# Products with the identity in four places of layer 0's second half

## The chip, the cores and the metric

The kernel runs on one core of a Trainium2 chip. The metric is the device time of one execution in microseconds (us). The core has five engines, each with an instruction queue of its own: TensorE (PE, matrix products; PEld is its weight load), VectorE (DVE), ScalarE (ACT), GpSimd (POOL) and SyncE (SP, which issues most DMAs). They meet through semaphores. PE's clock is granted at one of two levels, 1.2 or 2.4 GHz; the profile gives the granted share, 0.5 or 1.0.

## What is computed

A backbone of two layers on 256 latent and 256 context tokens of width 1024. Each layer has an attention half and a second half with a grouped mixture of 16 experts. Cut to what matters here (layer 0; tokens are the 256 + 256 rows together):

```python
x  = x + g1 * (y @ w_out[l])                     # end of the attention half
h  = _modulate(_rms(x, ffn_norm_g[l]), sh2, sc2)  # second half begins
scores = sigmoid(tokens @ router_w)               # route
...                                               # best group of 4, best 2 experts in it, weights
for e in range(N_EXPERTS):
    he = silu(t @ w_gate[e]) * (t @ w_up[e])
    y = y + gates[:, e:e + 1] * (he @ w_down[e])
x = x + g2 * yf                                   # combine
```

## The kernel before

All tensors are f32. The residual stream lies transposed in `x_t` (128 partitions x 8 blocks x 512 tokens), PE writes to eight PSUM banks, and each engine runs its own hand-written sequence; `wait_ge` on semaphores sets the order between engines, and within an engine the order is that of the program.

Layer 0's second half on PE runs so:

- `project_out` (product at L589): 8 output blocks of 8 products each, 128x128 weights against 512 columns.
- `added_sums` (L456): one product with a matrix of ones sums the squares over the partitions. ScalarE takes the root (L873), VectorE the reciprocal (L1168) and the scaling of each of the 8 blocks (L1172), ScalarE adds the shift (L883) and releases block k to PE.
- `route` (L623): the router's logits, for 4 tiles of tokens 8 products each, 16 moving columns. The first tile takes block k as it is released. Then 32 transposes (L632, `turn`) of the normalised rows to token order, evicted by ScalarE (L961). Meanwhile ScalarE takes the sigmoid and VectorE picks the experts (about 30 small operations, L1299 to L1325) and releases `mask_ready`.
- `sort_rows`: small bf16 products (L661 to L673) count each pair's rank; from these VectorE makes one-hot matrices (L1380, L1381), and PE sorts the rows with them (L692, 256 columns each), evicted by ScalarE (L973), which raises `sort_out`. The small product L684 makes the table of where GpSimd finds each chunk.
- `experts`: GpSimd copies a chunk of 32 sorted rows into a window (L1088), VectorE passes it on (L1421, `hc_ready`), and PE forms gate and up (L716) and down (L728) per chunk. Weights come through a ring of 9 slots; SP refills expert e's slots (L331) only when the last chunk of that expert is through PE. Each chunk's rows go to DRAM (`y_rows`).
- `combine`: when all rows are stored, GpSimd gathers them back by indirect DMA, ScalarE and VectorE scale and sum each of 4 tiles (L1011, L1526, which raises `y_summed`), PE transposes the tile (L801, 8 transposes), VectorE adds it to `x_t` (L1520), ScalarE squares it (L869) and PE sums the squares (L462).

Layer 1 follows with its projection (L489), attention, the second half of the same build for 2 tiles, and the output.

Of the kernel before, what the change touches and what calls it, by code (L numbers as in the profile page):

```python
# [27 lines left out]
KD = D // P  # L28
# [104 lines left out]
def backbone(nc, x, c, ctx_in, c_ctx, ada_w, ada_b, attn_norm_g, ffn_norm_g, w_in, qn_global, kn_global,  # L133
             qn_local, kn_local, sink_logit, w_out, router_w, router_b, w_gate, w_up, w_down, table, out):
    with ExitStack() as stack:
        def sb(name, shape, dt=F32):
            return stack.enter_context(nc.sbuf_tensor(name, shape, dt))
# [9 lines left out]
        x_t = sb("x_t", [P, KD, 512])  # L147
# [22 lines left out]
        bank = [stack.enter_context(nc.psum_tensor(f"bank{i}", [P, 512], F32)) for i in range(8)]  # L170
        y_rows = nc.dram_tensor("y_rows", [ROWS + CHUNK, D], F32, kind="Internal").ap()

        ident = cst[:, C_ID:C_ID + P]
# [230 lines left out]
        def _(pe):  # L404
            mm = nc.tensor.matmul
# [30 lines left out]
            def ada_turn(n):  # L436

                pe.wait_ge(parts_ready, n + 1)
                if 0 < n < 4:
                    pe.wait_ge(ada_summed, n)  # L440
                for m in range(4):
                    last = turn(ada_bank(n)[:, P * m:P * m + P], parts[:, P * m:P * m + P], ident)
                last.then_inc(ada_turned, 1)

            def first_sums():

                for k in range(KD):
                    pe.wait_ge(sq_ready, k + 1)
                    last = mm(bank[0][:, :], ones[:, :], sq[k % 2], start=(k == 0), stop=(k == KD - 1))
                    last.then_inc(sums_done if k == KD - 1 else sq_used, 1)  # L450

            def added_sums(l):

                width = P * TOK_TILES[l]
                pe.wait_ge(sq_added, (KD - 1) * (l + 1))
                mm(bank[0][:, 0:width], ones[:, :], rstd[:, 0:width], start=True, stop=True).then_inc(sums_done, 1)  # L456

            def tile_sums(tt):

                pe.wait_ge(tile_squared, tt + 1)  # L460
                for k in range(KD):
                    last = mm(bank[0][:, P * tt:P * tt + P], ones[:, :], tile_sq[tt][:, k, :],  # L462
                              start=(k == 0), stop=(k == KD - 1))
                if tt == TOK_TILES[0] - 1:
                    last.then_inc(sums_done, 1)
# [114 lines left out]
            def project_out(l):  # L580
                nt = TOK_TILES[l]
                pe.wait_ge(y_evac, sum(UNITS[:l + 1]) // 4)
                for m in range(KD):
                    if m >= 2:
                        pe.wait_ge(xw_ready, KD * l + m - 1)
                    for k in range(KD):
                        if m == 0:
                            pe.wait_ge(wout_in[k // 4], 16 * (l + 1))
                        last = mm(bank[4 + m % 2][:, 0:P * nt], wout[k // 4][:, k % 4, P * m:P * m + P],  # L589
                                  y_t[:, k, 0:P * nt], start=(k == 0), stop=(k == KD - 1))  # L590
                    last.then_inc(wo_mm, 1)
# [17 lines left out]
            def spread_columns(o, cols, signal):  # L609

                for i in range(4):
                    last = mm(o[:, P * i:P * i + P], cols[:, i:i + 1].to_broadcast([P, P]), ident,
                              start=(i == 0), stop=(i == 3))
                last.then_inc(signal, 1)
# [38 lines left out]
            def sort_rows():  # L653


                nt = TOK_TILES[0]
                pe.wait_ge(mask_ready, 1)
                mask = mask_b[:, 0:NE * nt].rearrange("p (t e) -> p t e", t=nt)
                for tt in range(nt):
                    o = bank[6][:, NE * tt:NE * tt + NE]  # L660
                    mm(o, upper_b[:, :], mask[:, tt, :], start=True, stop=False)  # L661
                    mm(o, ones_b[:, :], less_b[:, 0, tt, :], start=False, stop=False)
                    last = mm(o, ones_b[:, :], less_b[:, 1, tt, :], start=False, stop=True)
                last.then_inc(rank_mm, 1)
                for tt in range(nt):
                    for t2 in range(tt + 1):
                        mm(bank[7][:, NE * tt:NE * tt + NE], ones_b[:, :], mask[:, t2, :],
                           start=(t2 == 0), stop=(t2 == tt))
                    for s in range(2):
                        mm(bank[7][:, 64 + NE * tt:64 + NE * tt + NE], ones_b[:, :], less_b[:, s, tt, :],  # L670
                           start=(s == 0), stop=(s == 1))
                    for t2 in range(tt + 1):
                        last = mm(bank[7][:, 2 * 64 + NE * tt:2 * 64 + NE * tt + NE],  # L673
                                  upper_b[:, :] if t2 == tt else ones_b[:, :], mask[:, t2, :],
                                  start=(t2 == 0), stop=(t2 == tt))
                last.then_inc(base_mm, 1)

                pe.wait_ge(tok_ready, 2 * nt)
                for tt in range(nt):
                    pe.wait_ge(hot_ready, tt + 1)  # L680
                    if tt == nt - 1:
                        pe.wait_ge(table_ready, 1)
                        for t2 in range(nt):
                            last = mm(bank[6][0:1, P * t2:P * t2 + P], table_cols[:, t2:t2 + 1], ident,  # L684
                                      start=True, stop=True)
                        last.then_inc(table_mm, 1)
                    for half in range(2):
                        i = 2 * tt + half
                        if i >= 3:
                            pe.wait_ge(sort_out, i - 2)  # L690
                        for k in range(4 * half, 4 * half + 4):
                            last = mm(bank[2 * (i % 3) + k % 4 // 2][:, 256 * (k % 2):256 * (k % 2) + 256],  # L692
                                      tokm[:, tt, P * k:P * k + P], tile_hot[tt % 2], start=True, stop=True)
                        last.then_inc(sort_mm, 1)

            def experts(l):
                nt = TOK_TILES[l]

                def pick_rows(n):

                    pe.wait_ge(picks_ready, n + 1)
                    for tt in range(nt):
                        for q in range(4):
                            last = mm(bank[5][CHUNK * q:CHUNK * q + CHUNK, 0:256], picks[:, tt, :],  # L704
                                      tokm[:, tt, 256 * q:256 * q + 256], start=(tt == 0), stop=(tt == nt - 1))
                    last.then_inc(rows_mm, 1)
# [66 lines left out]
                pe.wait_ge(route_ready, l + 1)  # L773
                if LEAST[l] > 1:
                    pe.wait_ge(sort_out, 2 * nt)
                else:
                    pe.wait_ge(pos_ready, l + 1)
                    pe.wait_ge(tok_ready, 2 * sum(TOK_TILES[:l + 1]))
                    pe.wait_ge(g2_ready, 1)
                    pick_rows(0)  # L780
                    spread_columns(bank[6], pos, place_mm)
                    pe.wait_ge(share_ready, 1)
# [10 lines left out]
            def combine(l):  # L793
                nt = TOK_TILES[l]
                tb = sum(TOK_TILES[:l])
                for tt in range(nt):
                    pe.wait_ge(y_summed, tb + tt + 1)
                    if tt >= 2:
                        pe.wait_ge(xc_ready, tb + tt - 1)
                    for k in range(KD):  # L800
                        last = turn(bank[1 + 2 * (tt % 2) + k // 4][:, P * (k % 4):P * (k % 4) + P],  # L801
                                    tokm[:, tt, P * k:P * k + P], ident)
                    last.then_inc(c_turned, 1)
                    if l == 0 and tt >= 2:
                        tile_sums(tt - 2)
                if l == 0:
                    tile_sums(nt - 2)
                    tile_sums(nt - 1)
# [18 lines left out]
            for l in range(DEPTH):  # L827
                if l == 0:
                    first_sums()
                    for u in range(4):  # L830
                        ada_unit(u)
                        ada_turn(u)
                else:
                    pe.wait_ge(cst_in, 32)
                qkv(l)
                attention(l)
                project_out(l)
                added_sums(l)
                if l == 0:
                    pe.wait_ge(small_in, 32)  # L840
                route(l)
                experts(l)
                if l == 0:
                    combine(l)
# [759 lines left out]
```

## Time and profile before

| | before |
|---|---|
| median of 3 runs | 1114.2 us (1113.58 to 1119.62) |
| the profiled execution | 1118.5 us, of which 1116.8 us span |
| PE busy | 944.6 us (85%) |
| DVE, ACT, POOL busy | 432.9, 299.9, 114.9 us |
| mean granted clock of PE | 0.933 |

Times in the rows below are microseconds from the start of the span. L716 is line 716 of the kernel. A row of the order of time (the timeline) has start, duration, engine, line, operation, output and inputs, how many instructions are merged into it, and in square brackets how long the engine was idle before it and what ended that. The duration of a merged row of PE reaches to the modelled end of its last product, some 0.2 to 0.4 us behind the moment at which the next one can follow.

### The profile page before, as it was taken

Reading aid. Unit: us, or ns where it says so; the run is one execution under the profiler, and the core shown is the slowest. Engines: PE = TensorE matmul, PEld = TensorE weight load, DVE = VectorE, ACT = ScalarE, POOL = GpSimd, SP = SyncE. Lnnn points to the kernel's source line nnn. Section 1 sums busy time; section 2 is a strip of 40 time slices with the busy share of each in tenths; the row PEclk is TensorE's granted clock in tenths of the full one; section 3 lists DMA queues with packets and bytes.
Section 4 is the critical chain, followed back from the end, with each engine's and each line's share of the span. In section 5 each row is a group of like instructions: output and inputs, shape, how many; then the busy total and the mean of one; then the engine's idle time right before and its main releaser. Section 6 shows DMA issues by size and latency. Waiting matters only on the chain. (4 is left out here: it accounts for less than half of the span.)

```text
span 1116.8 us, 24536 instructions
## 1 busy us (share of the span) xinstructions
PE 944.6 (85%) x9667; PEld 569.5 (51%) x9668; DVE 432.9 (39%) x1189; ACT 299.9 (27%) x678; POOL 114.9 (10%) x242
## 2 busy tenths in 40 slices
PE   4699999898996979999998926998988786766997
PEld 3244555443444845555555515686567553433554
DVE  1446666567124611111111107486833531322343
ACT  3322245455013411111111105225733220111121
POOL 0000000000000023333433440000000000000000
PEclk9899999999896789999999968999998898888999
DMA  8994079698503008999899987006033299999961
GB/s 322 426 384 141 1 304 414 252 358 357 223 0 151 1 6 347 417 417 419 339 419 419 418 340 288 1 1 246 1 151 151 97 428 430 428 428 430 427 265 38
DMA packets 33041, 298.26 MB, mean 267 GB/s; under 512 B 9008, under 2 KB 10432, under 8 KB 16096
## 3 DMA queue, kind: packets, MB, share of 16 engines
q1 hardware_dynamic: 23264, 286.14, 62.3%
q0 software_dynamic: 8016, 11.21, 3.1%
q8 instruction: 33, 0.54, 0.2%
q10 hardware_dynamic: 1712, 0.23, 0.1%
q14 instruction: 16, 0.13, 0.0%
HBM read 289.51 MB, written 15.86 MB: 273 GB/s over the span
## 5 line engine op out<-in xcount | busy, mean ns | idle before, releaser
L716 PE MATMUL bank<-ring,rows_buf 128*32 128x256 f32 x4160 | 255.2, 400 | 70.8 <-DMA ring<-in_w_up_dram 35.5
L716 PEld LDWEIGHTS bank<-ring,rows_buf 128*32 128x32 f32 x4160 | 146.8, 115 | 176.7 <-issue 69.4
L489 PE MATMUL bank<-rows_buf,ring 128*128 128x512 f32 (+1 forms) x320 | 118.1, 524 | 12.5 <-ACT rows_buf L883 6.5
L728 PE MATMUL bank<-ring,rows_buf 128*32 128x256 f32 x2080 | 125.1, 380 | 1.0 <-ACT work L993 1.0
L1088 POOL COPY rows_buf<-rows_buf x176 | 71.1, 404 | 312.7 <-issue 260.8
L489 PEld LDWEIGHTS bank<-rows_buf,ring 128*128 128x128 f32 x320 | 62.5, 196 | 60.9 <-issue 46.9
L728 PEld LDWEIGHTS bank<-ring,rows_buf 128*32 128x32 f32 x2080 | 68.4, 110 | 46.4 <-issue 7.6
L589 PE MATMUL bank<-rows_buf,ring 128*128 128x512 f32 (+1 forms) x256 | 85.8, 498 | 1.0 <-DVE rows_buf L1226 1.0
L1182 DVE RECIPROCAL work<-work 128x512 f32<-128x512 f32 (+1 forms) x20 | 54.3, 2713 | 59.3 <-ACT work L893 59.3
L1427 DVE TENSOR_TENSOR rows_buf<-work,bank 128x128 f32<-128x128 f32 x42 | 12.1, 288 | 165.0 <-ACT work L987 165.0
L1204 DVE TENSOR_REDUCE rows_buf<-bank 128x1 f32<-128x512 f32 (+1 forms) x96 | 57.4, 598 | 44.7 <-PE bank L530 22.8
L589 PEld LDWEIGHTS bank<-rows_buf,ring 128*128 128x128 f32 x256 | 49.5, 194 | 37.7 <-issue 31.8
L943 ACT ACTIVATE rows_buf<-bank 128x512 f32<-128x512 f32 (+1 forms) x96 | 50.0, 522 | 59.8 <-PE bank L542 38.0
L1475 DVE TENSOR_TENSOR rows_buf<-rows_buf,bank 128x128 f32<-128x128 f32 x23 | 6.6, 288 | 137.8 <-ACT rows_buf L987 137.8
L932 ACT ACTIVATE ring<-bank,rows_buf 128x512 f32<-128x512 f32 (+1 forms) x96 | 58.3, 608 | 6.3 <-DVE rows_buf L1209 4.8
L542 PE MATMUL bank<-rows_buf,ring 128*128 128x128 f32 x320 | 49.1, 281 | 11.8 <-DVE ring L1219 10.5
L987 ACT ACTIVATE rows_buf<-bank 128x128 f32<-128x128 f32 x23 | 6.4, 278 | 193.1 <-PE bank L716 193.1
L542 PEld LDWEIGHTS bank<-rows_buf,ring 128*128 128x128 f32 x320 | 34.7, 141 | 33.2 <-DVE ring L1219 28.0
L530 PE MATMUL bank<-ring 64*128 64x128 f32 (+3 forms) x144 | 47.0, 434 | 1.8 <-DMA work<-ring 1.8
L530 PE MATMUL bank<-work,ring 64*128 64x128 f32 (+3 forms) x144 | 47.1, 434 | 0.0
L559 PE MATMUL bank<-rows_buf,ring 128*64 128x256 f32 x320 | 41.5, 399 | 4.1 <-ACT rows_buf L943 3.7
L987 ACT ACTIVATE work<-bank 128x128 f32<-128x128 f32 x42 | 11.7, 278 | 123.3 <-PE bank L716 123.3
(215 smaller groups left out, 1071.8 us busy)
## 6 DMA issues: line engine op xcount, KB each, us to landing
ring<-in_w_gate_dram SPq DMA_DIRECT2D x32, 2048.0 KB, 13.8
ring<-in_w_up_dram SPq DMA_DIRECT2D x32, 2048.0 KB, 18.5
ring<-in_w_down_dram SPq DMA_DIRECT2D x32, 2048.0 KB, 17.3
ring<-in_ada_w_dram SPq DMA_DIRECT2D x24, 2048.0 KB, 10.4
ring<-in_w_in_dram SPq DMA_DIRECT2D x8, 1536.0 KB, 24.5
y_rows<-in_table_dram SPq DMA_DIRECT2D x1, 8704.0 KB, 58.6
ring<-in_w_out_dram SPq DMA_DIRECT2D x4, 2048.0 KB, 10.6
y_rows<-work POOLq DMA_DIRECT2D x42, 128.0 KB, 10.4
```

Of the source, the lines that this page charges most:

```text
L489: last = mm(bank[1 + i % 2][:, 0:widths[i]], qk_weights(i, k), h_t[:, k, 0:widths[i]], start=(k == 0), stop=(k == KD - 1))
L530: last = mm(o[:, c0:c1], q_t, k_t[:, c0:c1], start=True, stop=(c0, c1) != masked)
L542: last = turn(bank[4 + n % 2][:, P * q:P * q + P], probs[:, n % 4, P * q:P * q + P], ident)
L559: last = mm(bank[6][HD * odd:HD * odd + HD, 0:256], v_tok[:, k0 // P + q, col:col + HD], probs_t[:, q, 256 * odd:256 * odd + 256], start=( ...
L589: last = mm(bank[4 + m % 2][:, 0:P * nt], wout[k // 4][:, k % 4, P * m:P * m + P], y_t[:, k, 0:P * nt], start=(k == 0), stop=(k == KD - 1))
L716: last = mm(o.rearrange("r (s c i) -> r s c i", s=2, c=KF), hc_t[l][:, k, :], w[:, :, k, :, CHUNK * q:CHUNK * q + CHUNK], start=(k == 0), ...
L728: last = mm(bank[4][CHUNK * q:CHUNK * q + CHUNK, 0:256], he_t[l][:, k, :], wd[:, k, 256 * q:256 * q + 256], start=(k == 0), stop=(k == KF ...
L932: do(probs[:, n % 4, 0:kn], bank[n % 4][:, 0:kn], ACT.Exp, bias=negmax[:, n:n + 1], scale=SCALE, accum_out=lsum[:, n:n + 1]).then_inc(exp_ ...
L943: do(probs_t[:, 0:nk, col:col + P], bank[4 + n % 2][:, 0:P * nk].rearrange("p (k q) -> p k q", k=nk), ACT.Identity).then_inc(pt_ready, 1)
L1088: copied = pool.tensor_copy(window[:, :, bass.ds(col, CHUNK)], rows[:, :, 0:CHUNK])
L1182: v.reciprocal(rstd[:, 0:n], rstd[:, 0:n])
L1204: link(v.tensor_reduce(smx[:, n:n + 1], bank[n % 4][:, 0:keys(tt)[1]], AX.X, ALU.max))
```

## The change

A helper `keep_busy(n, o)` on PE issues n products: the 128x128 identity as weights, one of the 8 blocks of `x_t` (128x512 f32) as the moving operand, and a whole PSUM bank as output. No semaphore is raised, and the bank's content isn't read before a later product starts it anew. It is called in four places, all of them in layer 0: 12 products behind `added_sums`, ahead of the wait for the small inputs and the logits; 5 in `sort_rows` ahead of the wait for the mask; 8 in `experts` behind the wait for the last sorted rows; 36 at the head of `combine`, ahead of the first wait for a summed tile.

```diff
+            def keep_busy(n, o):
+                for k in range(n):
+                    mm(o[:, :], ident, x_t[:, k % KD, :], start=True, stop=True)
...
                 nt = TOK_TILES[0]
+                keep_busy(5, bank[7])
                 pe.wait_ge(mask_ready, 1)
...
                 if LEAST[l] > 1:
                     pe.wait_ge(sort_out, 2 * nt)
+                    keep_busy(8, bank[0])
...
                 tb = sum(TOK_TILES[:l])
+                keep_busy(36, bank[7])
                 for tt in range(nt):
                     pe.wait_ge(y_summed, tb + tt + 1)
...
                 if l == 0:
+                    keep_busy(12, bank[7])
                     pe.wait_ge(small_in, 32)
```

## Rows read from the trace of the kernel before

**Rows 1.** Page, part 2: the granted clock in 40 slices of 27.9 us, tenths.
```profile
PEclk9899999999896789999999968999998898888999
```

**Rows 2.** Stretches: length, busy us (instructions) of PE, PEld, DVE, ACT, POOL; clock; DMA share; GB/s.
```profile
342.25:342.75 0.50, 0.00 (x0) 0.00 (x0) 0.50 (x1) 0.50 (x1) 0.00 (x0) 0.75 0.49 197
351.00:367.30 16.30, 14.94 (x65) 14.21 (x65) 4.56 (x12) 6.83 (x15) 0.00 (x0) 0.50 0.06 23
373.00:373.50 0.50, 0.50 (x6) 0.50 (x5) 0.43 (x3) 0.32 (x2) 0.00 (x0) 0.78 0.00 0
376.50:377.00 0.50, 0.50 (x3) 0.44 (x2) 0.47 (x3) 0.00 (x0) 0.00 (x0) 0.64 0.00 0
380.00:380.50 0.50, 0.50 (x3) 0.42 (x3) 0.00 (x0) 0.50 (x2) 0.00 (x0) 0.95 0.00 0
397.00:397.50 0.50, 0.00 (x0) 0.00 (x0) 0.00 (x0) 0.00 (x0) 0.17 (x2) 0.62 0.00 0
403.50:404.00 0.50, 0.50 (x12) 0.22 (x8) 0.00 (x0) 0.00 (x0) 0.00 (x0) 0.56 0.00 0
```

**Rows 3.** Groups by line and shape (L589), and order of time of PEld, warm and cold.
```profile
L589 PE MATMUL bank<-rows_buf,ring 128*128 128x512 f32 x128 | 57.9, 616 | 0.5 <-DVE rows_buf L1226 0.5
...
338.05 0.19 PEld L589 LDWEIGHTS bank<-rows_buf,ring 128*128 128x128 f32 x1 [0.24 <-issue]
338.48 0.19 PEld L589 LDWEIGHTS bank<-rows_buf,ring 128*128 128x128 f32 x1 [0.24 <-issue]
...
693.38 0.34 PEld L489 LDWEIGHTS bank<-rows_buf,ring 128*128 128x128 f32 x1 [0.52 <-ACT rows_buf L883]
694.23 0.34 PEld L489 LDWEIGHTS bank<-rows_buf,ring 128*128 128x128 f32 x1 [0.52 <-issue]
```

**Rows 4.** Order of time on PE, from the sums to the logits.
```profile
342.85 2.07 PE L456 MATMUL bank<-work,ones 128*128 128x512 f32 x2 [2.50 <-DVE work L1245]
351.11 1.32 PE L623 MATMUL bank<-rw,rows_buf 128*128 128x16 f32 x4 [6.18 <-ACT rows_buf L883]
...
356.60 10.85 PE L623 MATMUL bank<-rw,rows_buf 128*128 128x16 f32 x50 [0.19 <-ACT rows_buf L883]
```

**Rows 5.** Order of time on PE, transposes, rank products and sorting.
```profile
367.28 6.58 PE L632 MATMUL bank<-rows_buf 128*128 128x128 f32 x32
374.02 0.18 PE L661 MATMUL bank<-mask_b,upper_b 128*128 128x16 bf16 x1 [0.15 <-DVE mask_b L1325]
...
376.18 12.29 PE L692 MATMUL bank<-rows_buf 128*128 128x256 f32 x48 [0.99 <-DVE rows_buf L1381]
...
389.36 3.72 PE L692 MATMUL bank<-rows_buf 128*128 128x256 f32 x16
```

**Rows 6.** Order of time, from the last sorted rows to the second chunk.
```profile
393.11 1.08 ACT L973 ACTIVATE rows_buf<-bank 128x512 f32<-128x512 f32 x2 [0.64 <-PE bank L692]
...
398.87 6.14 PE L716 MATMUL bank<-ring,rows_buf 128*32 128x256 f32 x64 [5.79 <-DVE rows_buf L1421]
...
405.94 3.66 PE L716 MATMUL bank<-ring,rows_buf 128*32 128x256 f32 x64 [0.93 <-DVE rows_buf L1421]
```

**Rows 7.** Order of time, from the last expert product through the combine.
```profile
647.89 1.93 PE L728 MATMUL bank<-ring,rows_buf 128*32 128x256 f32 x32 [0.98 <-ACT work L993]
...
669.97 1.97 PE L801 MATMUL bank<-rows_buf 128*128 128x128 f32 x8 [20.14 <-DVE rows_buf L1526]
...
672.39 2.15 DVE L1520 SCALAR_TENSOR_TENSOR x_t<-bank,mods,x_t 128x128 f32<-128x128 f32 x8
...
675.78 1.09 PE L801 MATMUL bank<-rows_buf 128*128 128x128 f32 x8 [1.67 <-DVE rows_buf L1526]
...
678.91 4.22 DVE L1520 SCALAR_TENSOR_TENSOR x_t<-bank,mods,x_t 128x128 f32<-128x128 f32 x16
```

**Rows 8.** Order of time on SP's queue: the first refills of each layer.
```profile
421.13 0.38 SPq L331 DMA_DIRECT2D ring<-in_w_up_dram  x1
...
885.76 1.26 SPq L331 DMA_DIRECT2D ring<-in_w_up_dram  x1
```

## The prediction

> **What bounds the kernel now.** Read the clock line of the page first [rows 1]: TensorE (PE) runs at its upper level nearly throughout, and the dips in the slices from 307 to 419 us and from 642 to 698 us are layer 0's second half, where the change sits. The stretches by clock [rows 2] place the dips: 1.00 is 2.4 GHz, 0.50 is 1.2 GHz, and a value between dates a switch inside its half microsecond. Then the order of time there: in each of the four places PE waits for another engine, and beside the wait stands who ended it [rows 4 to 7]. So two things count per place: how long PE is free, and what the cold clock costs behind it.
>
> What is lost or won there stays in the end time. In both layers the weight refills begin only when PE has finished the first expert's products: 421.1 us in layer 0, 885.8 us in layer 1 [rows 8]. Ahead of that no refill is asked for, and a shift of PE shifts the transfers behind it by as much. I know of no slack that would swallow a delay.
>
> **The price of one product.** `keep_busy(n, o)` issues n products of the 128x128 identity with 512 f32 columns. `project_out` has 64 products of that shape in layer 0, and the trace shows 128 matmul records for them: two records each [rows 3]. Weight loads at the warm clock follow each other at 338.05 and 338.48, so a record takes 0.427 us; cold they stand at 693.38 and 694.23, so 0.853 us. A product costs 0.853 us warm, 1.707 us cold. No product of the trace has the identity against 512 columns of `x_t`, so these are the nearest rows; shape and type are the same, and half that price is rival A.
>
> **When the clock moves.** From the start of dense work to the rise: 376.2 to 380.0 (3.8 us), 398.9 to 403.9 (5.1), 367.3 to 373.2 (5.9) [rows 2, 5, 6]; I take 4.7. From the end of dense work to the fall: 2.1 us (L589 ended 2.5 us ahead of L456, at 340.35; fall at 342.5) and 4.0 (L692 ends at 393.1, fall at 397.1) [rows 2, 4, 5]; I take 4.0, the row that, like place 1, has nothing else falling into the pause. The logits L623 keep PE busy for 16 us with 16 moving columns each, and the clock stays at 0.50 [rows 2, 4]: I take it that they don't hold the clock up either.
>
> **Place 1, 12 products behind the sums (L456).** L456's second record is through at 342.85 + 2 x 0.853 = 344.56. With the rise at 342.85 + 4.7 = 347.6, 3.6 of the 24 records run cold and 20.4 warm (8.7 us): PE is free at 356.3 (355.8 to 356.9 for the other lags). Before, it was free for L623 at 351.1, but L623 was paced by ScalarE's shifts to 356.6 and only then ran its last 50 records in 10.85 us, 0.215 us each plus the 0.3 us of the last one's way through [rows 4]. So the products hide up to there, but 14 records that used to run in that time now come after. Their warm price isn't in the trace; between 0.215 (no gain) and half of it I take 0.1075, since the weight loads of L489 halve too [rows 3]. In 4.0 us warm 37 records run, the other 27 take 5.8 us: logits done at 356.3 + 4.0 + 5.8 + 0.3 = 366.4 instead of 367.45, that is -1.05 us (+0.9 if the clock falls after 2.1 us; at no warm gain at all +2.9).
>
> **Place 2, 5 products ahead of the mask.** PE had no free time here: L632's transposes run to 373.86, the rank products start at 374.02, and it was idle for 0.15 us [rows 5]. The mask comes 6.57 us behind the logits (367.45 to 374.02), now at 373.0. The transposes start at 366.1; 4.7 us of them cold (23 records of 0.206), 9 warm in 1.2 us, end at 372.0. The 10 records of the new products take 4.27 us: rank products at 376.3, +2.3 against 374.02 (+1.4 to +5.4 when the lags of both places take their ends). Everything behind them waits: VectorE's one-hots, L692, the copies of ScalarE. What it buys: L692 ran cold for 3.4 us, from 376.6 to 380.0 [rows 2], which cost 1.7 us. But between the new products and L692 remain 2.2 us (374.02 to 376.18) with only the small rank products, and a pause of that size has let the clock fall [rows 2]. Half of 1.7: -0.85.
>
> **Place 3, 8 products behind the sorted rows.** The last copy of ScalarE ends 1.1 us behind L692; 16 records take 6.83 us warm. Before, the first expert product came 5.8 us behind L692's end (393.08 to 398.87) [rows 5, 6], so the new ones overrun by 2.2 us. In return the first 64 records of L716 take 3.66 us, as the next 64 do, not 6.14: -2.5 us. Net -0.25.
>
> Places 1 to 3 together: +2.3 - 0.85 - 0.25 = +1.2 us (1.4 - 1.7 - 0.25 = -0.6 to 5.4 - 0.25 = +5.2).
>
> **Place 4, 36 products ahead of the combine.** PE is free from 649.8, when the last L728 ends, to 669.97, when the first summed tile comes: 20.1 us [rows 7]. 36 x 0.853 = 30.7 us, all of it warm, since PE comes from dense work: free at 649.8 + 30.7 = 680.5, 10.6 us late. The eight transposes of tile 0 then take 1.09 us as a warm tile's do, not 1.97, and VectorE's additions can begin at 681.6 instead of 672.39: +9.2. From 672.4 on VectorE alternates two long operations without a pause to 683.1, and what it did ahead of the first transposes (two scalings) it does early in either case, so that chain, the last squares and the last tile sums move by the same 9.2 (10.6 if the warm transposes win nothing). The cold start of layer 1's projection remains [rows 3]: the pause ahead of it isn't filled.
>
> What is next late: in place 4 the products themselves, in place 2 too; the waits that they were to fill are shorter than they are.
>
> **The sum.** +1.2 + 9.2 = +10.4 us. The profiled execution took 1118.5 us (span 1116.8 and 1.7 around it) and would take 1128.9; it lies 4.3 above the median of the runs shown, and I carry the difference over: 1114.2 + 10.4 = 1124.6 us.
>
> **Rivals.**
> A. A product costs one record, not two, as it would if the identity were passed in one go. It decides in place 4: the block fits into 20.1 us below 0.56 us a product. Then place 1 ends at 351.2, hidden, and the clock is down again before the unpaced logits: 0. Place 2: 2.1 us, +2.0 - 0.85. Place 3: 3.4 us, hidden, -2.5. Place 4: 15.4 us, done at 665.2, the clock down again 4.0 us later, ahead of 669.97: 0. Sum -1.35: 1112.9, not slower. For it speaks that the counts would then fit three of the four waits; against it every f32 product of the trace, two records each [rows 3].
> B. The narrow logits hold a warm clock though they don't raise it. Logits done at 356.3 + 64 x 0.1075 + 0.3 = 363.5, transposes warm to 367.2, new products to 371.5, rank products 2.5 us earlier than before, L692 warm throughout: -2.5 - 1.7 - 0.25 = -4.45, and +9.2: 1119.0. No row shows narrow work behind a warm stretch.
> C. Transposes don't count for the clock. Then L632 runs cold to 372.7, and of place 2's ten records 5.5 run cold in 4.7 us and 4.5 warm in 1.9: 379.3, 3.0 later: 1127.6. Against it: the clock rose at 373.2 with nothing but L632's transposes running since 367.3 [rows 2, 5]. The Trainium skill, "TensorE: Matmul & The Clock Gate", section "Part 4: PE-mode transpose", says that the full clock doesn't engage for transposes; by that rule the time would be C's. The trace differs, and the trace decides.
> D. The unread products are dropped on the way to the chip: 1114.2. No row speaks for it.
>
> **How the numbers follow.** Forecast 0.80, A 0.05, B 0.09, C 0.03, D 0.03. The forecast's own ends are 1114.2 - 0.6 + 9.2 = 1122.8 and 1114.2 + 5.2 + 10.6 = 1130.0, which takes C in. The range reaches down past B and up by 1.5 us, as the runs of before lie 6 us apart: 1117.5 to 1131.5. About 0.5% (5.6 us) is what a measurement can tell from no change: slower by more than that is the forecast and C, 0.82 after a little for a place 4 that is partly hidden; A, B and D lie within, with some of what is left, 0.14; 0.04 for faster, if A and B hold together.
>
> **What would show it.** The 36 products as a block of 30.7 us up to about 681, with the first transposes waiting for no tile; the additions of VectorE starting 9 us later against the end of the last L728; the rank products waiting for no mask and starting right behind ten new records; L716's first 64 records at 3.7 us; the clock falling within L623. Wrong it would be if the block ended ahead of the first summed tile (A), or if L623's later records came every 0.11 us throughout (B).

## The result, and the profile after

The changed kernel took 1126.57 us (median of 4) against 1113.89 us of the kernel before beside it: ratio 1.0107, 95% interval 1.0083 to 1.0131, or 11.9 us longer (9.2 to 14.6). A second comparison with more runs of the kernel before gave 1.0080 (1.0052 to 1.0108), 8.9 us longer. Forecast were 10.4 us and 1124.6 us.

The page: PE is busier by 41.2 us (before 944.6 us, 85%), its clock is up more of the time (0.955 of full on the mean, 0.933 before; slices as in [rows 1]), and the execution is longer all the same.

```profile
PE 985.8 (87%) x9789; PEld 584.2 (52%) x9790; DVE 433.0 (38%) x1189; ACT 299.4 (27%) x678; POOL 115.0 (10%) x242
...
PEclk9899999999898999999999999999998798888999
```

The order of time on PE in places 1 to 3, which answers to [rows 4 to 6]. L462 is the product of `keep_busy`; L629, L638, L668, L699 and L723 are L623, L632, L661, L692 and L716 of before.

```profile
343.40 2.08 PE L456 MATMUL bank<-work,ones 128*128 128x512 f32 x2 [2.50 <-DVE work L1255]
345.27 11.11 PE L462 MATMUL bank<-x_t,rows_buf 128*128 128x512 f32 x24
356.22 10.03 PE L629 MATMUL bank<-rw,rows_buf 128*128 128x16 f32 x64
366.08 5.81 PE L638 MATMUL bank<-rows_buf 128*128 128x128 f32 x32
371.74 4.46 PE L462 MATMUL bank<-x_t,rows_buf 128*128 128x512 f32 x10
376.03 0.17 PE L668 MATMUL bank<-mask_b,upper_b 128*128 128x16 bf16 x1
...
378.18 10.60 PE L699 MATMUL bank<-rows_buf 128*128 128x256 f32 x48 [1.00 <-DVE rows_buf L1391]
...
394.66 7.10 PE L462 MATMUL bank<-x_t,rows_buf 128*128 128x512 f32 x16 [1.27 <-ACT rows_buf L983]
401.69 3.66 PE L723 MATMUL bank<-ring,rows_buf 128*32 128x256 f32 x64
406.28 3.66 PE L723 MATMUL bank<-ring,rows_buf 128*32 128x256 f32 x64 [0.92 <-DVE rows_buf L1431]
```

Read it from the start of L456 (0.55 us later than before). The logits end after 22.85 us instead of 24.6, 1.75 us earlier. The rank products L668 have no wait in brackets any more: they stand right behind the new records and start after 32.63 us instead of 31.17. L699 runs its 48 records in 10.60 instead of 12.29 us. The first L723 starts directly behind the third block, warm, and ends after 61.95 us; before it was 62.16. So places 1 to 3 together are a draw in this execution.

Stretches by clock in the same places (columns as in [rows 2]):

```profile
346.50:347.00 0.50, 0.50 (x2) 0.19 (x1) 0.50 (x1) 0.00 (x0) 0.00 (x0) 0.94 0.84 360
...
360.00:360.50 0.50, 0.50 (x5) 0.50 (x5) 0.00 (x0) 0.00 (x0) 0.00 (x0) 0.71 0.00 0
366.00:370.00 4.00, 4.00 (x21) 4.00 (x21) 2.98 (x18) 2.24 (x5) 0.00 (x0) 0.50 0.00 0
370.00:370.50 0.50, 0.50 (x4) 0.50 (x3) 0.43 (x3) 0.37 (x1) 0.00 (x0) 0.55 0.00 0
...
371.00:405.00 34.00, 31.73 (x211) 21.12 (x209) 13.31 (x55) 11.65 (x21) 3.20 (x8) 1.00 0.00 1
```

The clock rises 3.2 us after the start of L456, falls within the logits at 360.2, rises again at 370.4 among the transposes, and then stays up.

The combine, order of time, answering to [rows 7] (L735 is L728, L810 is L801, L1530 is L1520, L495 is L489 of before):

```profile
648.33 1.93 PE L735 MATMUL bank<-ring,rows_buf 128*32 128x256 f32 x32 [0.97 <-ACT work L1003]
650.19 31.17 PE L462 MATMUL bank<-x_t,rows_buf 128*128 128x512 f32 x72
...
651.16 0.19 PEld L462 LDWEIGHTS bank<-x_t,rows_buf 128*128 128x128 f32 x1 [0.24 <-issue]
651.59 0.19 PEld L462 LDWEIGHTS bank<-x_t,rows_buf 128*128 128x128 f32 x1 [0.24 <-issue]
...
681.20 1.91 PE L810 MATMUL bank<-rows_buf 128*128 128x128 f32 x16
682.27 2.16 DVE L1530 SCALAR_TENSOR_TENSOR x_t<-bank,mods,x_t 128x128 f32<-128x128 f32 x8 [9.22 <-PE bank L810]
...
702.28 3.75 PE L495 MATMUL bank<-rows_buf,ring 128*128 128x512 f32 x4 [6.07 <-issue]
```

Here is the loss. From the end of the last expert product (650.26) to the first transposes 30.94 us pass instead of 20.14, and the bracket that held that wait is gone from L810 and stands in front of VectorE's addition: 9.22 us for PE. Layer 1's projection starts 52.0 us behind the last expert product instead of 42.6: +9.46 us. Its start before, from the chain that ended last (start, length, what):

```profile
686.32 6.07 issue
692.39 16.50 PE bank L489 x32
```

This is no accident of the pair: in the eight traces without products ahead of the combine, the kernel before among them, that stretch takes 42.1 to 43.8 us, in the three with the 36 products 52.0 to 52.3.

The whole difference of the two spans is 11.1 us (1127.9 and 1116.8): -0.2 for places 1 to 3, +9.46 for place 4, +0.55 ahead of the sums, +0.1 within layer 0's experts, and the other 1.2 behind the start of layer 1's projection.

### The profile page after: what moved, and what is told of

It is laid out like the page before. It is cut to its first block, busy times and chain, and to the rows that moved or that the text cites. A ratio compares the mean times of both kernels' runs of the same rounds, so it can differ in the third digit from the quotient of the medians.

```text
span 1127.9 us, 24780 instructions
## 1 busy us (share of the span) xinstructions
PE 985.8 (87%) x9789; PEld 584.2 (52%) x9790; DVE 433.0 (38%) x1189; ACT 299.4 (27%) x678; POOL 115.0 (10%) x242
## 4 chain that ended last, share of the span: by engine, by line
PE 59%; DMA 24%; DVE 7%; issue 4%; ACT 3%; POOL 1%; ACTq 1%; POOLq 1%; SPq 0%; DVEq 0%
DMA y_rows<-work 13%; PE bank L495 10%; DMA ring<-in_w_up_dram 10%; PE bank L723 8%; PE bank L595 8%; PE bank L462 5%; PE bank L735 4%; PE bank L565 3%; PE bank L432 3%; PE bank L536 3%; PE bank L548 2%; PE bank L629 1%; DVE rows_buf L1214 1%; PE bank L762 1%; PE bank L699 1%
## 5 line engine op out<-in xcount | busy, mean ns | idle before, releaser
L723 PE MATMUL bank<-ring,rows_buf 128*32 128x256 f32 x4160 | 251.2, 396 | 66.9 <-DMA ring<-in_w_up_dram 36.7
L723 PEld LDWEIGHTS bank<-ring,rows_buf 128*32 128x32 f32 x4160 | 144.0, 114 | 171.4 <-issue 69.9
L495 PE MATMUL bank<-rows_buf,ring 128*128 128x512 f32 (+1 forms) x320 | 118.7, 526 | 12.5 <-ACT rows_buf L893 6.5
L735 PE MATMUL bank<-ring,rows_buf 128*32 128x256 f32 x2080 | 125.0, 380 | 1.0 <-ACT work L1003 1.0
L495 PEld LDWEIGHTS bank<-rows_buf,ring 128*128 128x128 f32 x320 | 62.6, 197 | 61.4 <-issue 47.6
L735 PEld LDWEIGHTS bank<-ring,rows_buf 128*32 128x32 f32 x2080 | 67.7, 110 | 47.0 <-issue 7.6
L942 ACT ACTIVATE ring<-bank,rows_buf 128x512 f32<-128x512 f32 (+1 forms) x96 | 58.3, 607 | 6.3 <-DVE rows_buf L1219 4.9
L462 PE MATMUL bank<-x_t,rows_buf 128*128 128x512 f32 x122 | 53.8, 599 | 1.3 <-ACT rows_buf L983 1.3
```

The lines of the kernel that those rows point to most:

```text
L462: mm(o[:, :], ident, x_t[:, k % KD, :], start=True, stop=True)
L495: last = mm(bank[1 + i % 2][:, 0:widths[i]], qk_weights(i, k), h_t[:, k, 0:widths[i]], start=(k == 0), stop=(k == KD - 1))
L723: last = mm(o.rearrange("r (s c i) -> r s c i", s=2, c=KF), hc_t[l][:, k, :], w[:, :, k, :, CHUNK * q:CHUNK * q + CHUNK], start=(k == 0), ...
L735: last = mm(bank[4][CHUNK * q:CHUNK * q + CHUNK, 0:256], he_t[l][:, k, :], wd[:, k, 256 * q:256 * q + 256], start=(k == 0), stop=(k == KF ...
L942: do(probs[:, n % 4, 0:kn], bank[n % 4][:, 0:kn], ACT.Exp, bias=negmax[:, n:n + 1], scale=SCALE, accum_out=lsum[:, n:n + 1]).then_inc(exp_ ...
```

## Experiments

Line numbers shift by a few lines from kernel to kernel; L462 is always the new product. `...` marks a cut in an edit. The letters T, U and so on are theories, each named in the expectation where it first stands. The kernel before ran beside each group of runs, with medians of 1117.6, 1118.2 and 1117.6 us; its single executions there lie between 1113.5 and 1122.7 us, which is why the text goes by ratios and intervals.

### The last block alone

Against the changed kernel:

```diff
-                keep_busy(5, bank[7])
...
-                    keep_busy(8, bank[0])
...
                 keep_busy(36, bank[7])
...
-                    keep_busy(12, bank[7])
```

> Only the 36 products ahead of the combine stay. Theory T (a block costs what it overruns its wait by): +9.2 to +9.5 us against the kernel before, nearly the whole loss; the block ends some 30.9 us behind the last L728 and VectorE's first addition comes 9 to 10 us later than before. Rival U (a product costs the same wherever it stands, 11.9 us for 61, so 0.195 us each): +7.0 us. Rival V (the loss sits in layer 1, where the clock's cold stretches fall otherwise): no more than 2 us, and the span of layer 1 longer.

Measured: 1.0080 (1.0057 to 1.0103), 8.9 us longer (6.4 to 11.5). T's 9.2 to 9.5 lie in the interval; U's 7.0 does too, V's 2 does not. In its trace 30.94 us pass from the last expert product to the first transposes, as in the changed kernel's.

### The other three blocks alone

```diff
-                keep_busy(36, bank[7])
```

> Only the blocks of 12, 5 and 8 products stay, the one of 36 goes. T: what place 1 wins, place 2 takes: between -0.2 us (what the changed kernel's trace shows at the end of the first expert product, counted from the sums) and +1.2 us (the sum of the prediction). U: 25 x 0.195 = +4.9 us. V: about as much as with all four, over 5 us.

Measured: 0.9966 (0.9952 to 0.9979), 3.8 us faster. U and V fall: with 25 of the 61 products the kernel is no slower at all. But T had no gain of that size either (at most 0.2 us), and so this was run again:

> The blocks of 12, 5 and 8 products once more. Their first comparison gave 0.9966 (-3.8 us), while the traces show no gain to speak of between the sums and the end of the first expert product (62.16 us before, 61.96 and 61.94 with the blocks). If the stage is all, -0.2 to -1 us, ratio above 0.999; if something outside the stage is won too, -3 us or more again, and the trace of a usual execution should show where.

Measured: 0.9996 (0.9979 to 1.0012), no difference. The two intervals touch at 0.9979. In the two traces the stage from the sums to the end of the first expert product takes 61.94 and 60.45 us, before 62.16: between a draw and a gain of 1.7 us, by when the clock moves in place 1.

Nor is 62.16 a fixed mark. With no product in it the stage takes 62.31 us in the trace of the last block alone and 59.05 in that of the 22 products further below, where the sorting ran warm without help (order of time on PE; L698 and L722 are L692 and L716 of before):

```profile
342.78 1.12 PE L456 MATMUL bank<-work,ones 128*128 128x512 f32 x2 [2.50 <-DVE work L1252]
...
375.16 10.60 PE L698 MATMUL bank<-rows_buf 128*128 128x256 f32 x48 [1.00 <-DVE rows_buf L1388]
...
396.17 5.66 PE L722 MATMUL bank<-ring,rows_buf 128*32 128x256 f32 x64 [5.79 <-DVE rows_buf L1428]
```

So whether the three blocks win a few microseconds or none stays open; that they lose no more than 1.3 us is shown.

### The last block with 22 products

```diff
-                keep_busy(36, bank[7])
+                keep_busy(22, bank[7])
```
(against the changed kernel, with the other three taken out)

> Only the last block, with 22 products in place of 36: 22 x 0.858 = 18.9 us, done ahead of the first summed tile (20.1 us). T: no difference, within 0.5 us. Tile 0's transposes run warm and 0.9 us shorter, but VectorE is busy scaling tile 1 until after the cold ones too, so nothing is won either. U: +4.3 us. A rival W, that a warm start of the combine is worth its 0.9 us: -0.9 us.

Measured: 0.9992 (0.9973 to 1.0010). U falls; T and W both lie in the interval, and the order of time decides between them:

```profile
646.71 19.15 PE L462 MATMUL bank<-x_t,rows_buf 128*128 128x512 f32 x44
666.70 1.09 PE L808 MATMUL bank<-rows_buf 128*128 128x128 f32 x8 [0.85 <-DVE rows_buf L1533]
...
668.53 1.28 DVE L1533 SCALAR_TENSOR_TENSOR rows_buf<-rows_buf,wgt 128x1024 f32<-128x1024 f32 x1 [1.88 <-issue]
669.73 2.15 DVE L1527 SCALAR_TENSOR_TENSOR x_t<-bank,mods,x_t 128x128 f32<-128x128 f32 x8
669.87 1.95 PE L808 MATMUL bank<-rows_buf 128*128 128x128 f32 x8 [2.08 <-DVE rows_buf L1533]
```

L808, L1533 and L1527 are L801, L1526 and L1520 of before. The block ends 0.85 us ahead of the first summed tile, and that tile's transposes take 1.09 us instead of 1.97. VectorE's first addition (L1527) nevertheless starts only when the scaling of tile 1 (L1533) is done, as it does before, with cold transposes (the scaling of tile 1 there, ahead of the L1520 of [rows 7]):

```profile
671.18 1.28 DVE L1526 SCALAR_TENSOR_TENSOR rows_buf<-rows_buf,wgt 128x1024 f32<-128x1024 f32 x1 [1.27 <-ACT rows_buf L1011]
```

For the next tile the clock is down again, and its transposes take 1.95 us. So place 4 had nothing to win even with a block that fits: its cold transposes were beside VectorE's work.

### All four blocks at half width

```diff
-                    mm(o[:, :], ident, x_t[:, k % KD, :], start=True, stop=True)
+                    mm(o[:, 0:256], ident, x_t[:, k % KD, 0:256], start=True, stop=True)
```

> All four blocks with their counts, but each product takes 256 columns in place of 512, so 0.43 us warm. This is rival A of the prediction made true. T: place 1 is done at the moment at which the logits could start and wins nothing, place 2 costs 2.0 us and wins 0 to 1.7, place 3 is hidden and wins 2.5, place 4 is hidden and wins nothing: -2.3 to -0.5 us. U by the number of products: +11.9 us; U by their columns: +6.0 us.

Measured: 0.9973 (0.9956 to 0.9990), 3.0 us faster; T expected 0.5 to 2.3, and the interval reaches from 1.1 to 4.9. Both forms of U fall. The same 61 products, each half as long, turn the loss into a gain:

```profile
396.58 3.66 PE L723 MATMUL bank<-ring,rows_buf 128*32 128x256 f32 x64 [0.84 <-DVE rows_buf L1431]
...
644.99 15.81 PE L462 MATMUL bank<-x_t,rows_buf 128*128 128x256 f32 x72
664.60 1.97 PE L810 MATMUL bank<-rows_buf 128*128 128x128 f32 x8 [3.81 <-DVE rows_buf L1536]
```

The first expert product now waits for its rows again (0.84 us) and still runs warm; in place 4 PE waits 3.81 us behind the block, and the transposes are cold.

### The changed kernel beside its parts

No edit.

> The changed kernel once more, beside the parts of it on one chip. If the places add up as they were measured alone (ratio 1.008 for the 36 products, 0.9966 for the other three blocks), T expects 1.0046, about +5 us. If instead the blocks hinder each other, the ratio is that of the first comparison, 1.0107 or about +12 us, and something is missing in the sum.

Measured: 1.0080 (1.0052 to 1.0108). The sum with the second measurement of the three blocks is 1.0080 x 0.9996 = 1.0076, inside the interval; with the first it is 1.0046, just below. So the parts add up within what is open for the three blocks; that the blocks hinder each other is not shown.

### The block ahead of the mask alone

Against the kernel before, with the helper put in:

```diff
                 nt = TOK_TILES[0]
+                keep_busy(5, bank[7])
                 pe.wait_ge(mask_ready, 1)
```

> Only the 5 products ahead of the mask. T: ten records of 0.43 us stand ahead of the rank products, which had been waiting for 0.15 us: the rank products start 4.1 us later behind the logits, the sorting runs 1.7 us shorter if the clock now holds through it: +2.4 to +4.1 us. Rival X (these products are what makes the first three blocks win, as they carry the clock into the sorting and the first expert): -1 us or less.

Measured: 1.0008 (0.9996 to 1.0020), -0.4 to +2.2 us: a small loss at most. T's 2.4 to 4.1 lie above the interval, so T missed here, and X falls.

```profile
369.40 4.46 PE L462 MATMUL bank<-x_t,rows_buf 128*128 128x512 f32 x10
373.69 0.17 PE L668 MATMUL bank<-mask_b,upper_b 128*128 128x16 bf16 x1
...
375.84 10.60 PE L699 MATMUL bank<-rows_buf 128*128 128x256 f32 x48 [1.00 <-DVE rows_buf L1388]
```

The rank products start 9.96 us behind the logits, 6.57 before: 3.4 us later, not 4.1 as T had it, mostly because the transposes ahead of them took 5.99 us instead of 6.58. The sorting is warm (10.60 us for the 48 records) and gives 1.7 back.

### Blocks that fit, and one more

Against the changed kernel:

```diff
-                keep_busy(5, bank[7])
...
-                    keep_busy(8, bank[0])
+                    keep_busy(5, bank[0])
...
-                keep_busy(36, bank[7])
...
                 if l == 0:
                     keep_busy(12, bank[7])
```

> 12 products behind the sums, none ahead of the mask, 5 instead of 8 behind the sorted rows (4.3 us for a wait of 4.7), none ahead of the combine. T: logits done 1.7 us earlier, the rank products as much, the first expert product on time and warm (-2.5 us): -4.2 us, and up to 1.7 more or less by where the clock stands in the sorting. Rival X: no better than the first three blocks with the 5 (-3.8 us), the sorting colder.

Measured: 0.9942 (0.9921 to 0.9964), 6.5 us faster, more than T's 4.2 but with it in the interval (4.0 to 8.8). X falls again: its 3.8 lies outside, and the sorting ran warm (10.60 us).

```profile
342.01 12.16 PE L462 MATMUL bank<-x_t,rows_buf 128*128 128x512 f32 x24
354.00 8.94 PE L629 MATMUL bank<-rw,rows_buf 128*128 128x16 f32 x64
362.79 5.26 PE L638 MATMUL bank<-rows_buf 128*128 128x128 f32 x32
...
388.15 4.53 PE L462 MATMUL bank<-x_t,rows_buf 128*128 128x512 f32 x10 [1.27 <-ACT rows_buf L981]
392.67 3.66 PE L722 MATMUL bank<-ring,rows_buf 128*32 128x256 f32 x64
```

From the sums to the end of the first expert product this takes 55.28 us, against the 62.16 and 59.05 of the two traces above that have no products there; the warm sorting, 1.7 us, is in the 59.05 too.

The parts of it, each alone:

> Only the 12 products behind the sums. T: logits done 1.7 to 2.7 us earlier, rank products as much, the sorting up to 1.7 us shorter if it comes to run warm, the first expert product cold as before: -1.7 to -4.4 us. Rival U (0.2 us a product): +2.4 us.

Measured: 0.9977 (0.9961 to 0.9992), 2.6 us faster: within T, U falls.

> Only 5 products behind the sorted rows, 4.3 us in a wait of 4.7. T: the first expert product starts on time and takes 3.7 us in place of 6.1 to 6.4: -2.5 us. Rival: the second chunk is held up by VectorE and GpSimd anyway, and what the first wins is given back: 0.

Measured: 0.9968 (0.9952 to 0.9984), 3.6 us faster: T's 2.5 lies in the interval (1.8 to 5.4), the rival's 0 does not. With the 12 alone the first expert product is cold (order of time on PE):

```profile
393.31 6.31 PE L722 MATMUL bank<-ring,rows_buf 128*32 128x256 f32 x64 [5.79 <-DVE rows_buf L1428]
```

With the 5 alone it is warm:

```profile
392.40 4.53 PE L462 MATMUL bank<-x_t,rows_buf 128*128 128x512 f32 x10 [1.27 <-ACT rows_buf L980]
396.93 3.66 PE L722 MATMUL bank<-ring,rows_buf 128*32 128x256 f32 x64
```

Last, to the version with the blocks that fit, a block where the change has none:

```diff
                 else:
+                    keep_busy(6, bank[7])
                     pe.wait_ge(cst_in, 32)
                 qkv(l)
```

> As the one before, and 6 products (5.1 us) ahead of layer 1's projection, where PE waits for 6.1 us and the projection then runs cold for 5.1 us. T: 2.5 us less than the one before, some -6.7 us against the kernel before. Rival U (every product costs about 0.2 us): 1.2 us more than the one before.

Measured: 0.9920 (0.9895 to 0.9945), 8.9 us faster than the kernel before (6.2 to 11.7), with T's 6.7 in the interval. Its median, 1108.3 us, is 3.2 below the 1111.5 of the version without the six; by their single runs the two differ by about 0.2 to 5.7 us (95%), so that U, for which it is the slower one, falls. This version beats both kernels. Order of time on PE around the six products:

```profile
678.54 5.32 PE L462 MATMUL bank<-x_t,rows_buf 128*128 128x512 f32 x12
684.77 13.97 PE L495 MATMUL bank<-rows_buf,ring 128*128 128x512 f32 x32 [0.91 <-issue]
```

One stretch of it by clock (columns as in [rows 2]), first with the six products, then without them:

```profile
684.00:690.00 6.00, 5.23 (x13) 2.37 (x14) 5.27 (x14) 6.00 (x16) 0.00 (x0) 1.00 0.00 0
```
```profile
684.00:690.00 6.00, 4.73 (x6) 2.18 (x7) 5.77 (x15) 5.74 (x15) 0.00 (x0) 0.50 0.00 0
```

The projection gets 13 records through where it got 6.

## Why the prediction was right, and where it was not

- **The price of a product.** Two records of 0.429 us; 0.427 was taken. Rivals A and D are out by the row of 72 records in 31.17 us.
- **Place 4**, +9.2 forecast, +9.46 in the trace, 8.9 (6.4 to 11.5) alone. The mechanism was the one named: the block outlasts the wait, and VectorE's chain moves as a whole. What the prediction had only as "beside VectorE's work" the 22 products show: filling the wait all but 0.85 us of it wins nothing.
- **Place 1**, -1.05 forecast, -1.75 in the trace: the term was mis-sized through the lag of the rise, 3.2 us where 4.7 was taken, so the block left PE earlier. The fall came at 360.2, 4.0 us after the block and in the midst of the logits, so rival B is out. That it was the 4.0 taken is in part luck: in the other traces with the same 12 products it came 4.0 us after the block once and 5.1 to 5.3 us five times. The logits' warm price, which had no row, is half the cold one, as assumed: 37 of them ran in the 4.0 us before the fall.
- **Place 2**, forecast +2.3 at the rank products and -0.85 in the sorting; in the trace +1.46 and -1.7. The 0.7 of place 1 is most of the first difference. In the second the step failed that gave the warm sorting even odds: in all six traces with a block there (the changed kernel twice, the first three blocks twice, the half-width ones, the five alone) the clock held through the pause and the 48 records took 10.60 us; without it five of seven ran cold. In the trace of the five alone the block still costs more than it gives, 3.4 against 1.7 us; the measured -0.4 to +2.2 us does not settle it.
- **Place 3**, -0.25 forecast, 0.0 in the trace: the overrun was 2.5 us where 2.2 was taken (8.30 us from the last sorting record to the first L723, before 5.79), and 2.5 were won. With five products the first expert product starts on time (5.80 us behind the sorting in the trace of the five alone), and the whole 2.5 is won.
- **The sum of places 1 to 3**, +1.2 us forecast, came out as -0.2 in the trace and as 3.8 us faster or no difference in the two measurements. This step had the wrong sign in the likeliest case. It was the mis-sized lag and the even odds, 0.7 and 0.85 us, that made the difference in the trace.
- **Rival C** is out: the clock rose at 370.4 with nothing but transposes on PE since 366.1, as at 373.2 before, and the ten records behind them ran warm (4.46 us). The rule of the Trainium skill, "TensorE: Matmul & The Clock Gate", section "Part 4: PE-mode transpose", that transposes don't engage the full clock, is not borne out by this trace. By that rule the second block would have started cold and, as the prediction estimated, ended 3 us later.
- **The total**, 10.4 us: the first measurement, 11.9, is in line with the profiled pair's 11.1. That the forecast comes so near this is in part luck: it had 1.4 us too much for places 1 to 3 and no term for 1.9 us ahead of the sums, within layer 0's experts and behind layer 1's projection. Of the 1.2 us behind the projection the trace shows where they arise: PE needed 19.2 us from layer 1's logits to its first expert product, before 16.7, with the clock down for 17.1 us there instead of 13.7; other stages made up for a part. In the second trace of the changed kernel it is 16.3 us, and 16.9 with the 36 products alone, so this is taken for a dip of the clock that falls differently from execution to execution, not for an effect of the change.

## What to carry to other kernels

In this kernel, products that only keep the clock up cost nothing as long as they end before what PE waits for, and nearly their whole overrun beyond that (9.5 of 10.8 us ahead of the combine): count records and take the duration of one from the trace before choosing the number. Place them where dense, PE-bound work follows the wait directly (the first expert product and the next layer's projection, 3.6 and 3.2 us by the medians here), not ahead of work that another engine paces. A wait that is already nearly zero, as ahead of the mask, has no room for any.

## What was not expected

The clock and the time of one kernel tend to go together from execution to execution without any edit: among the 31 runs of the kernel before beside the first four experiments the shortest (1113.5 us) had a mean granted clock of 0.937 and the longest (1122.7 us) of 0.929. In the traces a dip at one step of the program can last 3.4 us in one execution and 6.8 in another: the one at the start of layer 0's `project_out`, which no edit touches, does, and from there to the sums PE took 58.3 to 58.5 us with the short one (five traces) and 60.0 to 60.7 with the long one (eight). A gain of 2 us from the clock lies within this spread.
